# Threshold search of the sparse attention: two of seven tiles compared on GpSimd and summed on ScalarE, and a shorter softmax chain for the sink heads

## The diff under test

1. From round 6 on (26 of the 32 rounds), GpSimd compares the tiles of 512 and 768 columns as soon as the trial threshold is there, ScalarE sums each of the two masks by a copy with an accumulator, and VectorE, which compares the other five, waits for both sums before it updates the threshold. GpSimd takes its compares in its program order: in a stage with attention they stand after the split of the first projection unit and before the other splits and the bias tiles.
2. The order of the rounds changes: of the six or two rounds between two attentions, one ("outputs") now stands ahead of the low parts of the attention output.
3. In the C heads, VectorE's softmax yields the negated maximum, the sink included, in the fused add-and-reduce itself; the three small operations behind it (maximum with the sink, difference, negation) are gone. ScalarE computes the sink's exponential in two operations of one column instead of one of two, and its exponentials take a scale of -1.

```diff
@@ -275,6 +275,8 @@
 JOB_PAIRS = [(n, c) for c in range(3) for n in range(2)]
 D0_JOBS = JOB_PAIRS + [(2, c) for c in range(3)]
+POOL_TILES = (3, 5)
+ALONE = 6
 BITS = 32
 SELECT_PARTS = BITS + N_IDX
 SELECT_AHEAD = {True: 6, False: 2}
...
@@ -284,8 +286,13 @@
     at = 0
     for b in range(4):
-        for step in [None] + list(range(NT + 3)):
-            n = SELECT_AHEAD[b % 2 == 0] if step is None else (step + 1) % 2
+        for step in ["outputs", None] + list(range(NT + 3)):
+            if step == "outputs":
+                n = 1 if b else 0
+            elif step is None:
+                n = SELECT_AHEAD[b % 2 == 0] - (1 if b else 0)
+            else:
+                n = (step + 1) % 2
             n = min(n, SELECT_PARTS - at)
             if (b, step) == (block, s):
                 return range(at, at + n)
...
@@ -352,7 +359,7 @@
         warm = sb("warm", [P, 1])
         neg_lam = sb("neg_lam", [P, 1])
         subln = sb("subln", [P, 1])
-        sinks = sb("sinks", [P, H_C])
+        sinks, neg_sinks = sb("sinks", [P, H_C]), sb("neg_sinks", [P, H_C])
         M = {}
...
@@ -954,21 +961,50 @@
                 pool.wait_ge(S["d_done"], At(phase)("jobs"))
+            def count(part):
+
+                if not ALONE <= part < BITS:
+                    return
+                pool.wait_ge(S["trial"], part - ALONE + 1)
+                for t in POOL_TILES:
+                    n = INDEX_TILES.index(t)
+                    nk = tile_spec("D", t)[3]
+                    cols = slice(MASK_AT[t], MASK_AT[t] + nk)
+                    pool.tensor_scalar(sel_mask[:, cols], acc_s[:, cols], trial[:, n:n + 1].bitcast(F32),
+                                       None, ALU.is_ge).then_inc(S["compared"], 1)
+
             def stage_splits(name, at, at_proj, at_down):
-                _, att, _, proj, _, kv = STAGES[name]
+                _, att, b, proj, nb, kv = STAGES[name]
                 if proj:
-                    for n in range(proj_part(proj, kv)["units"]):
+                    units = proj_part(proj, kv)["units"]
+                    for n in range(units):
                         if name in ("C0", "D1"):
                             pool.wait_ge(S["d_done"], At(name)("jobs") if n else
                                          (At("D0")("jobs", 6) if name == "C0" else At("C4")("jobs")))
                         split_unit(at_proj, n)
+                        if n == 0 and att == "C":
+                            counts(b, nb)
+                elif att == "C":
+                    counts(b, None)
                 if att and not kv:
                     split_unit(at_down, 0)
                 if proj:
                     bias_tiles(at_proj, proj)
                 if att and kv:
                     split_unit(at_down, 0)
+                if proj == "C":
+                    for part in select_parts(nb, None):
+                        count(part)
+
+            def counts(block, next_block):
+
+                for s in range(NT + 3):
+                    for part in select_parts(block, s):
+                        count(part)
+                if next_block is not None:
+                    for part in select_parts(next_block, "outputs"):
+                        count(part)
             def mixers(group):
                 for name in MIXERS[group]:
...
@@ -1649,7 +1685,18 @@
                 rows = DEC if tiles[0] == NT else P
                 act.activation(dst[0:rows, first:first + len(tiles), :], t_bank(at, g)[0:rows, 0:len(tiles), 0:cols], ACT.Copy).then_inc(S["t_ev"], 1)
-            def attend(at, kind):
+            def count(part):
+
+                if not ALONE <= part < BITS:
+                    return
+                for k, t in enumerate(POOL_TILES):
+                    n = INDEX_TILES.index(t)
+                    nk = tile_spec("D", t)[3]
+                    mask = sel_mask[:, MASK_AT[t]:MASK_AT[t] + nk]
+                    act.wait_ge(S["compared"], len(POOL_TILES) * (part - ALONE) + k + 1)
+                    act.activation(mask, mask, ACT.Copy, accum_out=n_found[:, n:n + 1]).then_inc(S["counted"], 1)
+
+            def attend(at, kind, block):
                 g = 0
                 for s in range(NT + 3):
                     if s >= 2:
...
@@ -1670,14 +1717,21 @@
                         t = s
                         nq, _, _, nk, _, _ = tile_spec(kind, t)
-                        act.wait_ge(S["negmax"], at("negmax", t + 1))
+                        if kind == "C":
+                            act.wait_ge(S["soft"], at("soft", MAPS * (t + 1)))
+                        else:
+                            act.wait_ge(S["negmax"], at("negmax", t + 1))
                         for m in range(MAPS):
                             pr = M[kind].prob[0:nq, t % PROB_RING[kind], m, 0:nk]
-                            act.activation(pr, pr, ACT.Exp, bias=M[kind].nm[0:nq, t, m:m + 1],
+                            act.activation(pr, pr, ACT.Exp, bias=M[kind].nm[0:nq, t, m:m + 1], scale=-1.0 if kind == "C" else 1.0,
                                            accum_out=M[kind].sm[0:nq, t, m:m + 1]).then_inc(S["exps"], 1)
                         if kind == "C":
-                            act.activation(M[kind].rr[0:nq, t, :], M[kind].rr[0:nq, t, :], ACT.Exp).then_inc(S["sinkexp"], 1)
+                            for m in range(MAPS):
+                                h = MAPS * block + m
+                                ins = act.activation(M[kind].rr[0:nq, t, m:m + 1], sinks[0:nq, h:h + 1], ACT.Exp,
+                                                     bias=M[kind].nm[0:nq, t, m:m + 1])
+                            ins.then_inc(S["sinkexp"], 1)
                     if s >= 2:
                         t = s - 2
                         nq = tile_spec(kind, t)[0]
...
@@ -1714,9 +1771,12 @@
                     act.activation(dst, src, ACT.Copy).then_inc(S["oth"], 1)
             def stage_copies(name, at, at_proj, at_down):
-                _, att, _, proj, _, kv = STAGES[name]
+                _, att, b, proj, nb, kv = STAGES[name]
                 if att:
-                    attend(at, att)
+                    attend(at, att, b)
+                if proj == "C":
+                    for part in select_parts(nb, "outputs"):
+                        count(part)
                 for n in range(3 * proj_part(proj, kv)["units"] if proj else 0):
                     projected(at_proj, proj, kv, n)
                     if att:
...
@@ -2052,12 +2115,19 @@
                     step(dve.tensor_scalar(trial[:, :], threshold[:, :], 1 << (BITS - 1 - part), None, ALU.bitwise_xor))
                     settle()
                 if part < BITS:
+                    helped = part >= ALONE
+                    if helped:
+                        dve.sem_inc(S["trial"], 1)
                     for n, t in enumerate(INDEX_TILES):
+                        if helped and t in POOL_TILES:
+                            continue
                         nq, _, _, nk, _, _ = tile_spec("D", t)
                         cols = slice(MASK_AT[t], MASK_AT[t] + nk)
                         step(dve.tensor_scalar(sel_mask[0:nq, cols], acc_s[0:nq, cols], trial[0:nq, n:n + 1].bitcast(F32),
                                                None, ALU.is_ge, ALU.add, accum_out=n_found[0:nq, n:n + 1]))
                     settle()
+                    if helped:
+                        dve.wait_ge(S["counted"], len(POOL_TILES) * (part - ALONE + 1))
                     step(dve.tensor_tensor(enough[:, :], n_found[:, :], n_sel[:, :], ALU.is_ge))
                     settle()
                     step(dve.copy_predicated(threshold[:, :], enough[:, :], trial[:, :]))
...
@@ -2114,15 +2184,18 @@
                                                             + P_GROUPS[kind][t - 2] // P_MAPS[kind] * maps))
                                 dve.memset(carry[32:33, MAPS * t + a:MAPS * t + a + 1], 0.0)
-                            dve.tensor_tensor_reduce(m.prob[0:nq, t % PROB_RING[kind], a, 0:nk], score_bank(a)[0:nq, 0:nk],
-                                                     m.bias[0:nq, 0 if kind == "A" else a, b0:b0 + nk], 1.0, NEG,
-                                                     ALU.add, ALU.max, m.mx[0:nq, t, a:a + 1]).then_inc(S["soft"], 1)
-                        dve.wait_ge(S["soft"], at("soft", MAPS * (t + 1)))
-                        if kind == "C":
-                            sk = sinks[0:nq, MAPS * block:MAPS * block + MAPS]
-                            link(dve.tensor_tensor(m.mx[0:nq, t, :], m.mx[0:nq, t, :], sk, ALU.max))
-                            link(dve.tensor_tensor(m.rr[0:nq, t, :], sk, m.mx[0:nq, t, :], ALU.subtract))
-                        dve.tensor_scalar(m.nm[0:nq, t, :], m.mx[0:nq, t, :], -1.0, None, ALU.mult).then_inc(S["negmax"], 1)
+                            prob = m.prob[0:nq, t % PROB_RING[kind], a, 0:nk]
+                            rows = m.bias[0:nq, 0 if kind == "A" else a, b0:b0 + nk]
```

(22 more changed lines are left out.)

## The program it belongs to

```python
def softmax_attend(q, k, v, bias, valid, sink=None):          # C heads
    s = einsum(q, k) * d ** -0.5 + bias
    s = where(valid, s, NEG)
    sk = broadcast(sink)                                      # one more column, dropped after
    p = softmax(concatenate([s, sk], -1), axis=-1)[..., :-1]
    return einsum(p, v)

def dsa_attend(q, q_idx, w_idx, q_pos, k, v, k_idx, k_pos, t5_d, n_sel):   # D heads
    dots = einsum(q_idx, k_idx) * D_IDX ** -0.5
    score = einsum(w_idx * H_IDX ** -0.5, relu(dots))
    score = where(chunk_visible(q_pos, k_pos), score, NEG)
    _, sel = lax.top_k(score, n_sel)
    ...                                                       # softmax over the selected keys
```

## Baseline

| | before |
|---|---|
| median of 3 runs | 3236.7 us (3229.56 to 3238.17) |
| profiled execution, its own time | 3230.16 us |
| its span in the profile | 3228.4 us |
| granted TensorE clock, mean | 0.938 |
| busy: PE / DVE / ACT / POOL | 92% / 45% / 29% / 24% |
| chain that ended last | PE 79%, DVE 13%, ACT 4%, issue 2% |
| line of the compares (L2058) in that chain | 5% |

### One profiled run, no edit

One profiled execution on the slowest core, in us unless ns is written; L12 is line 12 of the kernel. 1 busy time (PEld: TensorE's weight loads), 2 busy tenths in 40 slices (PEclk: granted clock), 3 DMA queues, 4 the chain that ended last, 5 costly groups with the idle time before them and its releaser, 6 DMA issues.

```text
span 3228.4 us, 47668 instructions
## 1 busy us (share of the span) xinstructions
PE 2982.5 (92%) x18006; PEld 2783.3 (86%) x18097; DVE 1439.2 (45%) x3442; ACT 923.8 (29%) x2243; POOL 771.4 (24%) x403
## 2 busy tenths in 40 slices
PE   7999999989999999998866777899989999999997
PEld 6999998979999999997555555788879999999995
DVE  3667444143223322226398888544463233222234
ACT  3777666141000000004321222345440000000014
POOL 2000012223333344331011101111114333343330
PEclk9999999999999999999766756899989999999999
DMA  5121223101111111110000000000001111111111
GB/s 144 52 78 58 58 65 109 41 27 53 46 45 45 39 41 51 44 45 10 12 19 17 18 24 7 27 17 18 28 20 53 46 43 42 39 52 45 45 32 54
DMA packets 209707, 138.13 MB, mean 43 GB/s; under 512 B 28082, under 2 KB 189554, under 8 KB 209586
## 3 DMA queue, kind: packets, MB, share of 16 engines
q1 hardware_dynamic: 208930, 136.27, 14.2%
q10 hardware_dynamic: 656, 0.26, 0.0%
HBM read 116.77 MB, written 19.71 MB: 42 GB/s over the span
## 4 chain that ended last, share of the span: by engine, by line
PE 79%; DVE 13%; ACT 4%; issue 2%; DMA 0%; POOL 0%; DVEq 0%; ACTq 0%; POOLq 0%
PE ps L1077 21%; PE ps L1079 21%; PE ps L1078 21%; DVE sel_mask L2058 5%; PE ps L1189 3%; PE ps L1368 3%; PE ps L1466 2%; PE ps L1347 1%; DVE Y L2228 1%; PE ps L1101 1%; PE ps L1335 1%; PE ps L1336 1%; PE ps L1556 1%; DVE yc L2419 1%; DVE Hl L2453 1%
## 5 line engine op out<-in xcount | busy, mean ns | idle before, releaser
L1077 PE MATMUL ps<-Xh,w_hi 128*128 128x352 f32 (+3 forms) x3216 | 1056.5, 329 | 38.7 <-DVE Xl L2424 24.9
L1078 PE MATMUL ps<-Xl,w_hi 128*128 128x352 f32 (+3 forms) x3216 | 1041.8, 324 | 0.0
L1079 PE MATMUL ps<-Xh,w_lo 128*128 128x352 f32 (+3 forms) x3216 | 1041.4, 324 | 0.0
L908 POOL TENSOR_TENSOR w_hi<-w_raw,zero 128x1024 fp32r<-128x1024 f32 x154 | 291.7, 1894 | 1785.2 <-PE ps L1079 1190.9
L1077 PEld LDWEIGHTS ps<-Xh,w_hi 128*128 128x128 f32 (+1 forms) x3216 | 609.5, 190 | 45.4 <-issue 31.1
L1078 PEld LDWEIGHTS ps<-Xl,w_hi 128*128 128x128 f32 (+1 forms) x3216 | 610.1, 190 | 1.0
L1079 PEld LDWEIGHTS ps<-Xh,w_lo 128*128 128x128 f32 (+1 forms) x3216 | 609.2, 189 | 0.5
L2451 DVE TENSOR_TENSOR hid_f<-ps,gate_s 128x352 f32<-128x352 f32 x132 | 69.1, 524 | 768.5 <-PE ps L1079 768.5
L910 POOL TENSOR_TENSOR w_lo<-w_raw,w_hi 128x1024 fp32r<-128x1024 f32 x154 | 374.6, 2432 | 12.1
L1077 PE MATMUL ps<-Hh,w_hi 128*128 128x352 f32 x1056 | 342.3, 324 | 9.8 <-DVE Hl L2453 9.8
L1079 PE MATMUL ps<-Hh,w_lo 128*128 128x352 f32 x1056 | 341.1, 323 | 0.0
(11 more groups left out here) (233 smaller groups left out, 3700.0 us busy)
## 6 DMA issues: line engine op xcount, KB each, us to landing
w_raw<-in_w_ffn_in_dram SPq DMA_DIRECT2D x176, 256.0 KB, 3.1
w_raw<-in_w_ffn_out_dram SPq DMA_DIRECT2D x88, 256.0 KB, 2.8
w_raw<-in_w_in_even_dram SPq DMA_DIRECT2D x48, 256.0 KB, 3.3
w_raw<-in_w_in_odd_dram SPq DMA_DIRECT2D x26, 256.0 KB, 3.4
x_in<-in_x_prompt_dram SPq DMA_DIRECT2D x8, 512.0 KB, 8.8
w_raw<-in_w_out_even_dram SPq DMA_DIRECT2D x16, 256.0 KB, 3.1
w_raw<-in_w_out_odd_dram SPq DMA_DIRECT2D x16, 256.0 KB, 3.2
out_dram<-Y SPq DMA_DIRECT2D x8, 512.0 KB, 2.7
```

Source lines behind the costliest of these rows:

```text
L908: pool.tensor_tensor(view(WH[w][:, :]), raw, zeros, ALU.add).then_inc(S["w_split"], 1)
L1077: pe.matmul(out, wh, hi, start=first, stop=False)
L1078: pe.matmul(out, wh, lo, start=False, stop=False)
L1079: return pe.matmul(out, wl, hi, start=False, stop=last)
```

## Forecast, written ahead of the run

TensorE was taken to bound the whole span, but VectorE the stages C1 to C4. Help in attentions 26 us, between attentions 20 and shorter softmax 9 sum to 55 us off: 3182 us, between 3163 and 3208.

## Timing with the edit

The edit hardly moved the run time (-0.32%).

The changed kernel takes 3220.66 us against 3231.82 us before, both medians of runs taken together: ratio 0.9968, 95% interval 0.9959 to 0.9977. By that ratio it is faster by 0.3%, about 10 us (11 us by the two medians), where 55 us were forecast.

The account below looks back on a forecast made before the run.

Parts of the forecast that it names:

- ScalarE's part of the help: Sum of a mask on ScalarE: about 1.0 us for 768 columns with its accumulator, from 0.6 us for 512 columns.
- 3 us taken off for later copies: Inside the attentions, 29 us from 18 helped rounds, taken as 26 since ScalarE copies the transposed probabilities later.
- a further gain between them: Between attentions, helped and moved rounds return 20 us of the 46.6 us TensorE waited for additions to Y.
- A helped round loses 1.6 us: In a 6.6 us search round, VectorE loses two compares of 0.74 and 1.01 us, overlapping a little: 1.6 us.
- The other chain: Beside VectorE's five compares (4.4 us): GpSimd at most 2.4 us, ScalarE about 1.0, with hand-overs 3.8 us; fits closely.
- The attentions give 26 us by the help and 9 by the softmax: Inside attentions: 18 helped rounds of 1.6 us, taken as 26 us; shorter softmax 0.47 us x 20 = 9 us.
- The shorter softmax gives 9 us: Three chained VectorE operations of about 0.16 us go, counting only every second step: 0.47 us x 20 = 9 us.
- Between the attentions 20 us come back: Eight helped rounds give 13 us, moved rounds another 6 us per stage; 20 of TensorE's 46.6 us wait taken.
- the 6 us in each of up to three stages: Rounds moved ahead of the low parts fill VectorE's wait for projection products: another 6 us each in up to three stages.
- The way to the other side: GpSimd's compares far slower or behind a weight split: helped rounds about 7.2 us, 26 x 0.6 more, 3250 us; slower: 0.04.

## Afterwards

### Why the prediction missed

**The main cause.** The forecast was 3182 us, 55 less than before, and at most 3208; measured were 3220.7 us, a ratio of 0.9968, about 10 us less. The step that failed is that ScalarE's part of the help fits beside VectorE's compares at almost no cost (26 us gained in the attentions, with 3 us taken off for later copies, and a further gain between them). The help, by which GpSimd compares two of seven tiles and ScalarE sums the masks, costs time. With the help taken out, and the new order and the shorter softmax kept, the kernel takes 3199.5 us, ratio 0.9898, which is 22 us faster than with it. What makes it cost is ScalarE: with GpSimd's compares kept and only ScalarE's 52 sums left out the ratio is 0.9864, so the sums cost 34 us, three times the 11 us that GpSimd's compares without them gain over no help. In VectorE's timeline the 26 helped rounds, from the first compare to the new threshold, took 165.9 us before, 164.4 us with the help, and 134.1 us with the compares alone.

**How the sums cost it.** ScalarE takes its instructions in order, and a sum is tied to both sides. In an attention it waits for GpSimd, whose two compares take 3.74 us, and the copies of the transposed probabilities, which used to be done while VectorE compared, stand behind it; TensorE waited 16.3 us for them where it had waited 1.1. Behind an attention it is the other way round: the sums stand behind copies that wait for TensorE. In the last round of the attention in C2 VectorE was done with its compares after 4.4 us but idled 6.37 us, and the round took 11.1 us instead of 6.4. The Trainium skill, "PSUM — Partial Sum Buffer", section "Engine vs sequencer instructions", calls the queues of ScalarE, VectorE and GpSimdE strictly first in, first out; the trace agrees: GpSimd's masks were ready at 1802.96, the first sum began at 1808.36. With sums of one column in the same places the ratio was 0.9918. So about half of the 34 us goes with their length; the other half stays with their place, and with the 0.20 us and the accumulator read of 0.19 us that such a sum still takes. Whether the sums would pay at another place of ScalarE's program was not tried.

**Point by point.**

- *A helped round loses 1.6 us.* Where nothing disturbed it, it lost 1.2: from 6.38 to 5.15 us from the first compare to the new threshold, and 1.1 from round to round (6.62 to 5.54). The five compares did take the predicted 4.4 us; VectorE then waited 0.41 us for the second sum. Over all 26 rounds only 1.5 us were lost (165.9 to 164.4).
- *The other chain, GpSimd's compares and ScalarE's last sum, takes 3.8 us and fits under the 4.4 us.* This step failed. GpSimd took 1.56 us for 512 columns and 2.20 for 768, 3.74 us in all, where at most 2.4 was estimated from an addition of two tensors (1.46 us for 768 columns). A comparison with one tensor and a scalar per partition was slower than that addition with two. The Trainium skill, "GPSIMD Engine Reference", section "4.1 Engine selection", has one-input operations roughly at line rate, in its row on elementwise additions, products and maxima. This comparison with one input tensor was not near VectorE's rate: 2.20 us on GpSimd against 1.01 on VectorE for the same tile. ScalarE's 0.84 us and its 0.19 us accumulator read for 768 columns were as estimated. The chain from the trial threshold to both sums was 5.0 us.
- *The attentions give 26 us by the help and 9 by the softmax.* In the stages C1 to C3, up to the last round of each attention (15 of the 18 rounds), they gave 13.7 us in all (165.9 to 152.2), of which the shorter softmax alone has 12.4. The help left 3.0 us against the same kernel without it (155.2), of which 1.7 lie in a single gap between two rounds of C3 that was 8.7 us instead of 7.0 without it, and a pair of steps took 11.1 us with help and 11.0 without. The size of what was to be had was not the error: with the two tiles compared by nobody the attentions fell by 31.6 us (165.9 to 134.3). The prediction named ScalarE's later copies but priced them at 3 us in all.
- *The shorter softmax gives 9 us.* Right: alone it measured 0.9974, 8.4 us (interval 0.9963 to 0.9985). Three operations of about 0.16 us went, but the fused operation behind the scores, for which the prediction had no term, became slower for 256 columns: 481 ns on average against 421 before. The stage without rounds, C4, went from 62.8 to 60.4 us with it.
- *Between the attentions 20 us come back.* Half right, and undone: the new order alone gave 0.9974 to 0.9898, about 25 us, since one round fills time in which VectorE waited for projection products. Behind the attentions 104.7 us became 87.1, 17.6 us less, which is the 6 us in each of up to three stages that the prediction had. The helped rounds in that stretch then took 16.7 us of it again (103.8): 5.5 us from round to round instead of 6.6 where nothing disturbed them, but 10.2 to 11.3 us from the first compare to the new threshold, instead of 6.4, where the sums stood behind ScalarE's copies of attention outputs and projections; in one of these GpSimd's compares were late too, behind its weight splits. The prediction had looked at the order of VectorE and at GpSimd's splits, for the losing side only, and not at what stands ahead of the sums on ScalarE.
- *The way to the other side, GpSimd far slower or behind a split, 3250 us.* The mechanism was named and came about in part, though its price did not: the 26 rounds took 6.3 us on average and not 0.6 us more than before, and order and softmax gave 33 us by themselves. The 3250 us also left out the 9 us of the softmax that the forecast itself had.

The parts as measured: softmax 8 us, order 25, GpSimd's compares 11, all faster; the sums 34 slower. They are the differences from one kernel to the next, so that they add up to the measured 10 us is no further proof.

### What to carry to other kernels

Before an engine with its own in-order work is given a link of a loop that another engine closes, read its program around that place in the trace: what it does in those microseconds now, who waits for that, and what its next instruction waits for. The link costs its length, the wait of everything behind it, and the wait of everything ahead of it: here the sums cost 34 us, and the compares taken off VectorE returned 11. Where a change bundles a reordering with a hand-off, run them apart: here the free reordering was worth 25 us, and the full bundle only 10.

### What the runs showed of the hardware that was not expected

- GpSimd's compare with a scalar per partition (f32 in, bf16 out) took 1562 ns for 512 columns and 2202 ns for 768, 2.5 ns a column by the difference. The starts of ScalarE's sums behind them, 1.60 us after the first compare began and 2.17 us apart, bear the two durations out. Its addition of two f32 tensors took 1463 ns for 768 columns.
- VectorE's compares did not suffer from GpSimd reading beside them: 1274 ns for 1024 columns and 1141 ns for 896, before and after, as means of 32 each.
- In three pairs of an attention TensorE was granted 0.50 of its clock, that is 1.2 GHz, while it was busy 29.5 of 34 us before the change. With the two tiles compared by nobody it was busy without a gap (30.00 of 30 us), and the granted clock was 0.50 as well.
